# Another order of one attention step, and the first pool_w transfer in two halves

**Profiler page.** The page is one execution under the profiler, slowest core; times in us unless marked ns, Lnnn a source line. Parts: engine busy times, 40 slices in busy tenths (PEclk is TensorE's granted clock), DMA queues, the critical chain, the costliest instruction groups (busy, mean ns, idle before and its releaser), DMA issues.

```text
span 1732.7 us, 21002 instructions
## 1 busy us (share of the span) xinstructions
PE 1720.7 (99%) x7828; PEld 1418.1 (82%) x7828; DVE 1068.7 (62%) x1343; ACT 805.6 (46%) x1062; POOL 57.1 (3%) x65
## 2 busy tenths in 40 slices
PE   9999999999999999999999999999999999999998
PEld 8888888888888888888777888888888888888887
DVE  7666666666666444555676656666666666654554
ACT  6544444444444443446665554444444444444443
POOL 1100000000000000002010100000000000000000
PEclk9999999999999999999999999999999999999999
DMA  8565665555555655555434555565665655665562
GB/s 291 185 194 193 192 193 191 192 192 192 191 193 175 204 194 170 205 201 177 145 122 147 194 176 194 192 193 193 193 193 193 193 194 194 206 207 185 178 212 104
DMA packets 163145, 326.36 MB, mean 188 GB/s; under 512 B 5652, under 2 KB 5780, under 8 KB 162840
## 3 DMA queue, kind: packets, MB, share of 16 engines
q1 hardware_dynamic: 162944, 324.67, 56.7%
q10 hardware_dynamic: 152, 1.06, 0.2%
HBM read 323.61 MB, written 2.10 MB: 188 GB/s over the span
## 4 chain that ended last, share of the span: by engine, by line
PE 96%; DVE 2%; ACT 1%; DMA 1%; SPq 0%; issue 0%; DVEq 0%
PE acc L998 32%; PE acc L1000 31%; PE acc L999 31%; PE acc L1018 1%; DMA raw<-pool_w_in 1%; DVE w_lo L637 0%; PE acc L1147 0%; PE acc L1175 0%; DVE prob L852 0%; PE acc L1162 0%; ACT prob L490 0%; ACT w_hi L340 0%; PE acc L1126 0%; DVE mx L833 0%; PE acc L1033 0%
## 5 line engine op out<-in xcount | busy, mean ns | idle before, releaser
L632 DVE TENSOR_TENSOR w_lo<-raw,w_hi 128x1024 fp32r<-128x1024 f32 x584 | 703.3, 1208 | 563.6 <-ACT w_hi L337 560.2
L337 ACT ACTIVATE w_hi<-raw 128x1024 fp32r<-128x1024 f32 x584 | 604.9, 1037 | 787.8 <-PE acc L1000 785.3
L998 PE MATMUL acc<-w_hi,xT_hi 128*128 128x512 f32 x1568 | 613.0, 391 | 0.0
L1000 PE MATMUL acc<-w_hi,xT_lo 128*128 128x512 f32 x1568 | 610.3, 389 | 0.0
L999 PE MATMUL acc<-w_lo,xT_hi 128*128 128x512 f32 x1568 | 610.2, 389 | 0.0
L998 PEld LDWEIGHTS acc<-w_hi,xT_hi 128*128 128x128 f32 x1568 | 294.4, 188 | 63.0 <-issue 1.5
L1000 PEld LDWEIGHTS acc<-w_hi,xT_lo 128*128 128x128 f32 x1568 | 294.3, 188 | 61.4
L999 PEld LDWEIGHTS acc<-w_lo,xT_hi 128*128 128x128 f32 x1568 | 294.4, 188 | 60.1
L998 PE MATMUL acc<-w_hi,hT_hi 128*128 128x512 f32 x858 | 335.9, 391 | 1.4 <-DVE w_lo L632 1.4
L1000 PE MATMUL acc<-w_hi,hT_lo 128*128 128x512 f32 x858 | 334.0, 389 | 0.0
L999 PE MATMUL acc<-w_lo,hT_hi 128*128 128x512 f32 x858 | 333.9, 389 | 0.0
(11 more groups left out here) (115 smaller groups left out, 431.1 us busy)
## 6 DMA issues: line engine op xcount, KB each, us to landing
raw<-w_gate_in SPq DMA_DIRECT2D x88, 1024.0 KB, 5.2
raw<-w_up_in SPq DMA_DIRECT2D x88, 1024.0 KB, 5.2
raw<-w_down_in SPq DMA_DIRECT2D x64, 1024.0 KB, 5.0
raw<-w_down_in SPq DMA_DIRECT2D x32, 768.0 KB, 4.3
raw<-w_q_in SPq DMA_DIRECT2D x16, 1024.0 KB, 5.1
raw<-w_o_in SPq DMA_DIRECT2D x16, 1024.0 KB, 5.1
raw<-pool_w_in SPq DMA_DIRECT2D x4, 1024.0 KB, 12.3
raw<-w_kv_in SPq DMA_DIRECT2D x4, 1024.0 KB, 5.0
```

What stands on the lines that cost most here:

```text
L337: nc.scalar.activation(w_hi[:, i % RING, 0:tiles * C], slot, ACT.Copy).then_inc(hi_ready, 1)
L632: nc.vector.tensor_tensor(w_lo[:, i % RING, 0:tiles * C], slot, w_hi[:, i % RING, 0:tiles * C].bitcast(F32), ALU.subtract).then_inc(unit_r ...
L998: nc.tensor.matmul(dst, at_hi[:, k, tok], w_hi[:, w, cols], start=first and kk == 0, stop=False)
L1000: last = nc.tensor.matmul(dst, at_lo[:, k, tok], w_hi[:, w, cols], start=False, stop=end)
```

**Timings so far.**

- time, median of 3 runs: 1734.8 us (1734.56 to 1735.6)
- profiled execution: 1734.48 us, span 1732.7 us
- mean granted clock of TensorE: 0.999
- PE busy: 1720.7 us (99%)
- DVE busy: 1068.7 us (62%)
- ACT busy: 805.6 us (46%)
- chain that ended last: PE 96%, DVE 2%, ACT 1%, DMA 1%

**Reference program.**

```python
# layer 0
xn = rmsnorm(h, pool_norm[0])
pooled = multiscale_pool(xn)              # causal means over 2, 4, 8, 16 tokens, minus xn, by feature group
y = einsum('bsgc,gce->bsge', pooled, pool_w[0]) + pool_b[0]      # four groups of 512 x 512
h = h + y.reshape(B, S, D) * pool_scale[0]
h = h + swiglu(rmsnorm(h, ffn_norm[0]), w_gate[0], w_up[0], w_down[0])
# layer 1
kv = rmsnorm(h, kv_norm) @ w_kv           # partial rotary on k
q = rope_partial(rmsnorm(h, attn_norm[0]) @ w_q[0], pos)
scores = einsum('bnqhgd,bnkhd->bnhgqk', qc, kb) * Dh ** -0.5
probs = softmax(concatenate([scores, sink]))[..., :-1]
out = einsum('bnhgqk,bnkhd->bnqhgd', probs, vb)
h = h + out.reshape(B, S, H * Dh) @ w_o[0]
h = h + swiglu(rmsnorm(h, ffn_norm[1]), w_gate[1], w_up[1], w_down[1])
return rmsnorm(h, final_norm)
```

**Patch.** Step 7 of a group's attention is placed ahead of the weight unit that it stood behind, on ACT and DVE. The exponentials of item 3 move from step 7 to step 6 on ACT. On DVE the normalisation of item 2 moves from step 7 to the end of step 6, and that of item 3 stands ahead of the low parts of the output. TensorE's order is not changed. At the start, the first block of pool_w comes in two halves with a semaphore each, and the band tables of groups 1 to 3 are issued between the halves instead of ahead of the block; ACT and DVE both take the first weight unit ahead of the first mix result, which was the other way round for its first bank.

```diff
--- before.py
+++ after.py
@@ -227,6 +227,7 @@
         xsq_dve = sem("xsq_dve")
         band_ready = sem("band_ready")
         band0_in = sem("band0_in")
+        half_in = sem("half_in")
         ident_ready = sem("ident_ready")
         consts_ready = sem("consts_ready")
         mix_full = sem("mix_full")
@@ -266,7 +267,6 @@
                 if t == 0:
                     sp.dma_start(band[:, 0:1, :], bands[:, 0:1, :]).then_inc(band0_in, 16)
             sp.dma_start(gains[:, :, :], gain_cols).then_inc(gains_in, 16)
-            sp.dma_start(band[:, 1:, :], bands[:, 1:, :]).then_inc(band_in, 16)
 
             def load(lap, i, w, k0, tiles, col):
 
@@ -286,7 +286,12 @@
                 for i, (k0, a, c) in enumerate(LOADS_F):
                     load(LAP_DOWN[l] + 3 * b, i, down_v[l], k0, a + c, b * C)
 
-            for g in range(NBLK):
+            sp.dma_start(raw[:, 0, 0:2 * C].rearrange("p (k n) -> p k n", k=2),
+                         pool_v[0][:, 0:2, :]).then_inc(raw_in[0], 16)
+            sp.dma_start(band[:, 1:, :], bands[:, 1:, :]).then_inc(band_in, 16)
+            sp.dma_start(raw[:, 0, 2 * C:4 * C].rearrange("p (k n) -> p k n", k=2),
+                         pool_v[0][:, 2:4, :]).then_inc(half_in, 16)
+            for g in range(1, NBLK):
                 load(LAP_POOL, g, pool_v[g], 0, 4, 0)
                 if g == 1:
                     sp.dma_start(scale_b[:, :], pool_scale.partition_broadcast(P)).then_inc(scale_in, 16)
@@ -421,11 +426,12 @@
                 root(t, t)
 
             ac.wait_ge(gains_in, 16)
-            mix_hi_part(0, [0])
             for i in range(8):
+                if i == 1:
+                    ac.wait_ge(half_in, 16)
                 round_hi(LAP_POOL, i, 2, (i % 2) * 2 * C)
                 if i == 0:
-                    mix_hi_part(0, [1])
+                    mix_hi_part(0)
                 if i in (1, 5, 7):
                     mix_hi_part((i + 1) // 2 if i == 1 else (i - 1) // 2)
             turn_hi(FILL_POOL, xT_hi, 0, G_FFN0)
@@ -544,9 +550,9 @@
                 if s == 6:
                     prob_turn(g, 0)
                     exps(NCH * g + 2)
+                    exps(NCH * g + 3)
                 if s == 7:
                     o_hi_part(g, 0)
-                    exps(NCH * g + 3)
                 if s == 8:
                     prob_turn(g, 1)
                 if s == 9:
@@ -561,6 +567,8 @@
                     root(3)
             for g in range(GROUPS):
                 for i, (k0, tiles, off) in enumerate(UNITS_D):
+                    if g >= 2 and i == 2:
+                        attention_step(g - 2, 7)
                     round_hi(LAP_Q + g, i, tiles, off, G_ATTN, k0)
                     if i == 2:
                         ac.wait_ge(unit_used, 8 * (LAP_Q + g))
@@ -581,20 +589,24 @@
                         kT0 = acc[:, TURN, :].rearrange("d (g s) -> d g s", g=GROUPS)
                         nc.scalar.activation(kT[:, :, 0, :], kT0, ACT.Copy)
                         nc.scalar.activation(kT[:, :, 1, CHUNK:], kT0[:, :, CHUNK:], ACT.Copy).then_inc(t_free[0], 1)
-                    if g >= 2 and i < 5:
+                    if g >= 2 and i < 5 and i != 2:
                         attention_step(g - 2, i + 5)
                     if g >= 1 and i >= 5:
                         attention_step(g - 1, i - 3)
             for n, (job, i) in enumerate(O_FIRST):
                 k0, tiles, off = UNITS_D[i]
+                if n == 2:
+                    attention_step(2, 7)
+                if n == 10:
+                    attention_step(3, 7)
                 round_hi(LAP_O, n, tiles, (n % 2) * 2 * C)
                 if n == 2:
                     ac.wait_ge(unit_used, 8 * LAP_O)
                     ac.wait_ge(t_full[1], FILL_G + FILL_Q * 2 + 1)
                     q_out(JOB_Q + 3, q)
-                if n < 5:
+                if n < 5 and n != 2:
                     attention_step(2, n + 5)
-                if n >= 5:
+                if n >= 5 and n != 10:
                     attention_step(3, n - 3)
             for b in range(2, NBLK):
                 for i, (k0, tiles, off) in enumerate(UNITS_D):
@@ -744,11 +756,10 @@
                 nc.vector.tensor_scalar(band_r[:, 1:, cols], band[:, 1:, cols], r[:, t:t + 1], None,
                                         ALU.mult).then_inc(band_ready, 1)
             ve.wait_ge(gains_in, 16)
-            mix_lo_part(0, [0])
             for i in range(8):
                 split_lo(LAP_POOL, i, 2, (i % 2) * 2 * C)
                 if i == 0:
-                    mix_lo_part(0, [1])
+                    mix_lo_part(0)
                 if i == 4:
                     pool_out(0)
                 if i in (1, 5, 7):
@@ -888,10 +899,10 @@
                     row_stats(NCH * g + 2)
                     row_stats(NCH * g + 3)
                     prob_turn(g, 0)
+                    normalise(NCH * g + 2)
                 if s == 7:
-                    normalise(NCH * g + 2)
+                    normalise(NCH * g + 3)
                     o_lo_part(g, 0)
-                    normalise(NCH * g + 3)
                 if s == 8:
                     prob_turn(g, 1)
                 if s == 9:
```

**After the run.** Change in run time: -0.21%.

The changed kernel takes 1731.07 us (median of 20 runs) where the kernel before takes 1734.7 us (20 runs): 3.6 us less, a ratio of 0.9979 with a 95% interval of 0.9972 to 0.9986. One of the 20 executions of the changed kernel took 1909.78 us at a granted clock of 0.85 and is left out of the ratio. The two profiled executions differ by 3.22 us (1734.48 and 1731.26), and the traces explain that much.

The account below looks back on a forecast made before the run. TensorE was taken to bound the kernel, busy for 1720.7 of 1732.7 us. From 1734.8 us, 2.6 for the attention and 0.2 for the start were subtracted, giving 1732.0 us, range 1730.8 to 1734.3.

Parts of the forecast that it names:

- the three classes: Whole kernel: faster by over 0.2% (below 1731.3 us) chance 0.25, within 0.2% 0.69, slower by over 0.2% 0.06.
- Four of five waits, some 2.6 us: Attention: probability transposes' weight loads wait 3.4 us for the normalisation in five waits; four go, saving some 2.6 us.
- The delayed weight units stay hidden: Attention: delayed weight units lie three units ahead of TensorE, about 2.7 us each, so about 2 us delay stays hidden.
- The other side, 1738.5 us: Attention: w_lo or rotated q up to 1.5 us late in each of four groups, about 1738.5 us; slower by over 0.2%: 0.06.
- The start: 0.8 us earlier, 0.2 kept: Start: first product 0.8 us earlier through the split block, but TensorE reaches the hblk turn at 37.66 only 0.2 us earlier.

**Why the prediction was right.**

**The outcome.** The prediction was 1732.0 us (1730.8 to 1734.3), as 2.6 us from the attention and 0.2 us from the start, with 0.69 on a change within 0.2% and 0.25 on faster by more. Measured were 1731.07 us, 3.6 us less than 1734.7, just beyond 0.2%. The range held it, but the likeliest of the three classes was not the one that came, though by only 0.2 us.

**The main cause.** TensorE transposes the probabilities of a group in two halves, each as soon as DVE has normalised them and has freed the two banks that they are written to. In the second half (items 2 and 3) of groups 0 to 2 DVE came late: the weight loads of these transposes waited 3.4 us for it. With item 3's exponentials and normalisation, and the output's high and low parts, ahead of a weight unit on ACT and DVE, these waits are zero, and the stretch from the key transposes to the last turn of the output projection takes 210.71 us instead of 213.65. With the attention part alone and the old start it takes 210.64 us, and the kernel 1731.73 us against 1734.53. With the start part alone it takes 213.55 us, and the kernel 1734.02. So 2.9 to 3.0 us of the change lie there.

**Four of five waits, some 2.6 us.** Four of the five waits of these weight loads were forecast to go. This term was undersized: all five went, for 2.94 us. The idle time ahead of these weight loads fell from 4.1 to 1.0 us. The normalisation of item 3 was expected about 2.5 us earlier, and ended 3.7 us earlier (841.85 for 845.53 us), so nothing of it was left at the transposes. Nor was the normalisation the whole cause. The first four transposes of such a half waited 0.39 us in group 0: their item was normalised by 843.56, but the low part that frees their bank ended only at 843.89, and they began at 844.01 us. The new order brings this low part forward too.

**The delayed weight units stay hidden.** The units that now follow the attention work come about 2 us later on ACT and DVE, and this was forecast not to reach TensorE. Right. In group 0 the high part of the delayed unit (w_hi) began at 841.19 instead of 839.35 us, q was written out 1.85 us later, and TensorE waited for none of it. The rotated q was ready at 848.1 us and used at 851.0.

**The other side, 1738.5 us.** The fear was that the delayed unit's low part or the rotated q would come late for TensorE, by up to 1.5 us in each of four groups; on 1732.0 that makes 1738.0 us, not 1738.5. In the changed kernel neither was late. A late low part does occur when the same step is put ahead of the unit without moving the exponentials, but for 0.4 us only; another 2.5 us were waits for the copy of the transposed probabilities, and the kernel took 1733.36 us. The exponentials and normalisations moved with the step left behind its unit gave 4.7 us of waits where 3.4 had been, and 1735.76 us. The prediction counted the gain as one of starting earlier, and did not see that either part would have lost most of it without the other.

**The start: 0.8 us earlier, 0.2 kept.** Right in what limits it and nearly in size. The first product began 0.68 us earlier, held back as forecast by the band tables, which DVE got to scale only at 12.54 us instead of about 11.2, and 0.27 us were left at the key transposes. What takes the lead back is the third block of pool_w, which lands at 21.8 us with its bytes behind the same queue: with 1 MB of pool_scale put behind it instead of ahead, it was there at 19.4 us, and 0.49 of 0.58 us of the lead were kept. With the start part alone it was there at 21.66 us, 0.2 us before that of the changed kernel, and 0.46 of 0.90 us were kept. The place was not the forecast one: TensorE was to be held where it turns hblk, at 37.66 us, but it already waited ahead of the fourth mix, at 28.64 us, for low parts that DVE had put behind the third block.

**What stays open.** The medians differ by 3.6 us and the traces by 3.2. The two profiled executions differ by 3.22 us too, so the traces account for all of theirs, and the rest lies between executions: the runs of the kernel before spread from 1734.3 to 1736.3 us, and two other sets of them have medians of 1734.53 and 1734.83 us. No single wait was found for it.

**What to carry to other kernels.**

When helpers prepare tiles several units ahead of the engine that bounds the kernel, their spare lead can pay for small work that this engine will want sooner: put that work ahead of a unit, and check each thing that the unit and what comes after it feeds. Where a consumer waits for several things (here the data and the free bank), move what makes all of them; one alone can shift the wait or lengthen it. An earlier first product is worth only what the next fixed arrival leaves of it, so look for the next DMA that an off-path engine waits for.

**What the runs showed that I had not expected.**

The two halves of the reordering are far from additive. Measured from the key transposes to the last turn of the output projection, the exponentials and normalisations moved with step 7 behind its weight unit made the kernel 1.0 us longer, and step 7 moved ahead of its unit with its inner order kept 1.27 us shorter, a sum of 0.3 us less; together they gave 3.0. These are differences of one trace each. In the traces both ACT and DVE keep their program order: in the first of these two kernels item 3's exponentials ahead of a w_hi put off that unit's w_lo by 1.5 us (842.22 for 840.72), and DVE stood idle for 1.61 us with the next normalisation behind it. The Trainium skill, TensorE: Matmul & The Clock Gate, section "Architectural detail: the array is 16× 32×32, not 1× 128×128", calls the queues of ACT and DVE strictly first in, first out; the trace agrees with those 1.61 us.

A wait can name one of two causes only. In the kernel whose exponentials and normalisations alone were moved the weight loads of the transposes were put down to the normalisation (4.7 us) and the matmuls of the same transposes to the low parts (3.0 us). The low parts came last: the first four transposes take the probabilities of item 2, normalised by 840.6 us, and write the bank that the first of two low parts (844.98 to 845.72 together) sets free; they began at 845.53.

The start varies from run to run by as much as the split of the first pool_w block gained. The first block's first unit, with the same queue ahead of it, was taken up at 13.63 to 14.08 us in four kernels with the old start, and the key transposes stand at 800.94 to 801.36 us in them; the same mark stands at 800.47 to 800.69 us in the three with the new start (in one of them pool_scale comes later as well). So the gain of the start is a trace's 0.3 to 0.9 us, and one pair of profiles would not have settled it.
